# V projections, out-projection halves and the next group's projections issued through a work queue

## The diff under test

The V projections of tiles 1 to 3, the two halves of each output projection and the 18 projection blocks of the next group become entries of one first-in-first-out list `fq`. `pop` issues the next entry at fixed places of a turn: after `gamma1`, in the middle of `beta`, after `beta`, and after `alpha`. `need_v(t)` issues entries until tile t has its V. The rest is drained after turn 6. The last key and value rows go out through `f32a` in place of `f32c`.

```diff
--- before.py
+++ after.py
@@ -762,8 +762,8 @@
         for kk in range(8):
             K.tt(w_out_sb[:, kk, :], w_out_sb[:, kk, :], gabc[:, :], ALU.mult, [wM_r, gabc_r], [wM_r])
 
-    def out_proj(t0, np_, xres_tile, xres_r, gate, gate_r, folded=False):
-        for half in range(2):
+    def out_proj(t0, np_, xres_tile, xres_r, gate, gate_r, folded=False, halves=(0, 1)):
+        for half in halves:
             pp, pp_r = nps()
             for m in range(4):
                 K.mm(pp[0:np_, :], oT[:, m, t0:t0 + np_], w_out_sb[:, m, half * 512:(half + 1) * 512], m == 0, False,
@@ -821,7 +821,7 @@
         project_fm(TM, *cs_b[0])
         for g in range(NG):
             chk("m2")
-            for t in range(4):
+            def vproj_a(t, g=g):
                 pv, pv_r = nps()
                 for kk in range(8):
                     K.mm(pv[:, 0:128], hT[:, kk, t * 128:(t + 1) * 128], w_in_sb[:, kk, 2304:2432], kk == 0, kk == 7,
@@ -830,8 +830,8 @@
                     K.cp(Vp[:, 1 + t, :, hp, hp * 64:(hp + 1) * 64],
                          pv[:, 0:128].rearrange("p (v e) -> p v e", v=2), [pv_r], [Vp_r])
                 if g == NG - 1 and t == 3:
-                    K.cp(f32c[:, 0:128], pv[:, 0:128], [pv_r], [f32c_r])
-                    K.dma(SP, wv_p[l], f32c[:, 0:128], [f32c_r], [out_r], f32c_r)
+                    K.cp(f32a[:, 0:128], pv[:, 0:128], [pv_r], [f32a_r])
+                    K.dma(SP, wv_p[l], f32a[:, 0:128], [f32a_r], [out_r], f32a_r)
                     pk, pk_r = nps()
                     for kk in range(8):
                         K.mm(pk[:, 0:256], hT[:, kk, 384:512], w_in_sb[:, kk, 512:768], kk == 0, kk == 7,
@@ -839,11 +839,35 @@
                     K.cp(f32b[:, 0:128].rearrange("p (v e) -> p v e", v=2),
                          pk[:, 0:256].rearrange("p (v e) -> p v e", v=2)[:, :, 0:64], [pk_r], [f32b_r])
                     K.dma(SP, wk_p[l], f32b[:, 0:128], [f32b_r], [out_r], f32b_r)
+
+            def vproj_b(t):
                 pw, pw_r = nps()
                 for kk in range(8):
                     K.mm(pw[:, :], hT[:, kk, t * 128:(t + 1) * 128], w_in_sb[:, kk, 2432:2944], kk == 0, kk == 7,
                          [hT_r, wM_r], [pw_r])
                 K.cp(vr[:, t, :], pw[:, :], [pw_r], [vr_r])
+
+            vproj_a(0)
+            vproj_b(0)
+            fq = []
+            vdone = [True, False, False, False]
+            for t in (1, 2, 3):
+                fq.append(("va", t, (lambda t=t: vproj_a(t))))
+                fq.append(("vb", t, (lambda t=t: vproj_b(t))))
+
+            def pop(n=1):
+                for _ in range(n):
+                    if not fq:
+                        return
+                    kind, t_, fn = fq.pop(0)
+                    fn()
+                    if kind == "vb":
+                        vdone[t_] = True
+
+            def need_v(t_):
+                while not vdone[t_]:
+                    pop()
+
             chk("m3")
             if g + 1 < NG:
                 ncomp(g + 1, [0, 1])
@@ -868,29 +892,55 @@
                                    Sbf_b[1 - ci], Sbf_b[ci])
 
             def beta(t):
+                need_v(t)
                 ret_pre(rst[t])
                 att_pv(ast[t])
+                pop()
                 ret_mid(rst[t])
 
             def gamma1(t):
                 ret_back(rst[t])
 
-            def gamma2(t, g=g):
+            def gamma2_a(t, g=g):
                 row = g * TM + t * 128
                 sl = 2 + (t % 2)
                 K.dma(SP, xt[sl][:], xin[row:row + 128, :], rd(row // 128), [xt_r[sl]], xt_r[sl])
-                out_proj(t * 128, 128, xt[sl], xt_r[sl], gabc, gabc_r, folded=True)
+                out_proj(t * 128, 128, xt[sl], xt_r[sl], gabc, gabc_r, folded=True, halves=(0,))
+
+            def gamma2_b(t, g=g):
+                row = g * TM + t * 128
+                sl = 2 + (t % 2)
+                out_proj(t * 128, 128, xt[sl], xt_r[sl], gabc, gabc_r, folded=True, halves=(1,))
                 K.dma(PL, xout[row:row + 128, :], xt[sl][:], [xt_r[sl]], [xout_r[row // 128]], xt_r[sl])
 
+            pendq = {"p": None}
+
+            def qblock(blk, ncs):
+                def run():
+                    newp = proj_block(blk, TM, *ncs)
+                    if pendq["p"] is not None:
+                        rot_finish(pendq["p"])
+                    pendq["p"] = newp
+                return run
+
             for i in range(7):
+                if 0 <= i - 3 < 4:
+                    fq.append(("g2", i - 3, (lambda t=i - 3: gamma2_a(t))))
+                    fq.append(("g2", i - 3, (lambda t=i - 3: gamma2_b(t))))
+                if g + 1 < NG and i in (5, 6):
+                    ncs = cs_b[(g + 1) % 2]
+                    order = [0, 1, 2, 3, 10, 11, 12, 13] if i == 5 else [6, 7, 8, 9, 4, 5, 14, 15, 16, 17]
+                    for blk in order:
+                        fq.append(("pj", blk, qblock(blk, ncs)))
                 if 0 <= i - 2 < 4:
                     gamma1(i - 2)
+                pop()
                 if 0 <= i - 1 < 4:
                     beta(i - 1)
+                pop()
                 if i < 4:
                     alpha(i)
-                if 0 <= i - 3 < 4:
-                    gamma2(i - 3)
+                pop(2 if len(fq) > 4 else 1)
                 if i == 2 and g + 1 < NG:
                     ncomp(g + 1, [2, 3])
                     if g + 2 < NG:
@@ -901,13 +951,12 @@
                     if g + 1 < NG:
                         load_cs(g + 1)
                         transpose_mod([0, 1, 2, 3], 128, 0, bsel_prompt)
-                if g + 1 < NG:
-                    ncs = cs_b[(g + 1) % 2]
-                    if i == 5:
-                        proj_blocks([0, 1, 2, 3, 10, 11, 12, 13], TM, *ncs)
-                    if i == 6:
-                        proj_blocks([6, 7, 8, 9, 4, 5, 14, 15, 16, 17], TM, *ncs)
                 chk(f"L{i}")
+            while fq:
+                pop()
+            if pendq["p"] is not None:
+                rot_finish(pendq["p"])
+                pendq["p"] = None
             chk("m5")
         K.dma(SP, st_p[l], S[:], [S_r], [out_r], S_r)
```

## What the kernel has to compute

```python
h = modulate(xp, g_mix[l], sh1p, sc1p)
qa, ka, va, qr, kr, vr, gr = project(h, w_in[l], pos_p)          # D=1024 -> 2816 columns
ao = window_attention_prompt(qa, ka, va, att_sinks[l], rel_bias)  # 8 heads of 64
ro, st = retention_prompt(qr, kr, vr)                             # 4 heads of 128, state carried on
# merge_heads:
r = ret_o * lax.rsqrt(jnp.mean(ret_o * ret_o, axis=-1, keepdims=True) + EPS)
r = r.reshape(bsz, seq, RET_V_W).astype(gr.dtype) * jax.nn.silu(gr)
mixed = jnp.concatenate([att_o.astype(gr.dtype), r], axis=-1)
xp = xp + ga1p[:, None, :] * jnp.einsum('bse,ed->bsd', mixed, w_out)
```

## Baseline

| What | Before |
|---|---|
| Median of 3 runs | 16157.67 us |
| Profiled execution, its own time | 16158.2 us |
| Its span (slowest core; the cores are 16132.0 to 16156.8) | 16156.8 us |
| TensorE matmuls busy | 13610.8 us, 84% |
| VectorE busy | 6260.9 us, 39% |
| ScalarE busy | 6217.9 us, 38% |
| Mixing phase, 2000 to 2800 us: TensorE busy, granted clock | 658.86 of 800 us, 0.87 |
| MLP phase, 4400 to 6400 us: TensorE busy, granted clock | 1881.59 of 2000 us, 0.99 |
| One group, 2004.9 to 2117.4 us: TensorE busy, granted clock | 90.71 of 112.50 us, 0.89 |

### Its profile

How to read it: one execution, slowest core, us unless ns; L and a number is a source line. 1 busy time by engine, 2 the same in 40 slices (tenths; PEclk the granted TensorE clock), 3 DMA queues, 4 the chain that set the end, 5 groups by cost and what they waited for, 6 DMA issues and landing times.

```text
span 16156.8 us, 264785 instructions; the slowest of 8 cores (16132.0 to 16156.8 us)
## 1 busy us (share of the span) xinstructions
PE 13610.8 (84%) x92498; PEld 8285.3 (51%) x92498; DVE 6260.9 (39%) x11373; ACT 6217.9 (38%) x13556; POOL 405.6 (3%) x724
## 2 busy tenths in 40 slices
PE   3888888886799999999948888888858999999998
PEld 1444444443566666666624444444435666666665
DVE  2444444443233333333324444444433333333333
ACT  1444444443233333333314444444433333333333
POOL 0000000000000000000000000000000000000000
PEclk6888888887899999999968888888879999999999
DMA  5111111112201000010041111111122101001010
GB/s 98 59 58 61 57 62 54 63 59 61 62 34 36 35 35 36 34 38 34 31 90 63 55 62 58 59 60 58 62 64 54 38 33 37 35 35 38 32 38 28
DMA packets 282883, 809.99 MB, mean 50 GB/s; under 512 B 39084, under 2 KB 97492, under 8 KB 279016
## 3 DMA queue, kind: packets, MB, share of 16 engines
q0 software_dynamic: 153600, 365.54, 8.1%
q1 hardware_dynamic: 127976, 427.51, 7.9%
HBM read 612.74 MB, written 277.14 MB: 55 GB/s over the span
## 4 chain that ended last, share of the span: by engine, by line
PE 74%; ACT 11%; DVE 5%; DMA 4%; issue 4%; ACTq 0%; DVEq 0%; SPq 0%; POOL 0%; POOLq 0%
PE psf L158 73%; ACT hT L174 4%; ACT f32b L174 3%; ACT arena L174 2%; DVE arena L178 2%; ACT f32a L174 1%; DVE f32a L178 1%; PE psb L163 1%; DMA arena<-w_in_p 1%; DMA aux<-w_ada 1%; DMA arena<-w_up_p 1%; ACT xsb L174 1%; DMA arena<-w_down_p 1%; DVE S L178 1%; DVE aux L178 0%
## 5 line engine op out<-in xcount | busy, mean ns | idle before, releaser
L158 PE MATMUL psf<-hT,arena 128*128 128x256 bf16 (+2 forms) x42784 | 5719.3, 295 | 149.8 <-DMA arena<-w_up_p 116.0
L158 PEld LDWEIGHTS psf<-hT,arena 128*128 128x128 bf16 x42784 | 4146.0, 98 | 1653.9 <-issue 177.5
L158 PE MATMUL psf<-arena,aux 128*128 128x512 bf16 x16512 | 3714.7, 387 | 241.2 <-DVE aux L178 184.4
L158 PE MATMUL psf<-arena 128*128 128x128 bf16 (+3 forms) x16768 | 2504.8, 300 | 1081.4 <-DVE arena L178 833.5
L158 PEld LDWEIGHTS psf<-arena,aux 128*128 128x128 bf16 x16512 | 1632.6, 100 | 2241.2 <-issue 416.3
L158 PEld LDWEIGHTS psf<-arena 128*128 128x128 bf16 (+2 forms) x16768 | 1353.1, 110 | 2206.6 <-issue 1923.3
L174 ACT ACTIVATE arena<-psf 128x512 bf16<-128x512 f32 (+2 forms) x2372 | 1367.9, 583 | 2360.8 <-PE psf L158 2138.7
L174 ACT ACTIVATE f32a<-psf 128x256 f32<-128x256 f32 (+2 forms) x2344 | 945.3, 403 | 2211.6 <-PE psf L158 2059.2
L174 ACT ACTIVATE hT<-psb,mfm,AB 128x256 bf16<-128x256 bf16 (+2 forms) x1664 | 1022.9, 615 | 1933.0 <-PE psb L163 1793.4
L178 DVE TENSOR_TENSOR f32c<-psf,gabc 128x512 f32<-128x512 f32 x512 | 354.0, 691 | 2707.6 <-PE psf L158 2017.7
L178 DVE TENSOR_TENSOR aux<-f32a 128x256 bf16<-128x256 f32 (+1 forms) x2080 | 877.6, 422 | 919.5 <-ACT f32a L174 867.0
(11 more groups left out here) (74 smaller groups left out, 6052.9 us busy)
## 6 DMA issues: line engine op xcount, KB each, us to landing
xt<-xsc SPq DMA_DIRECT2D x512, 512.0 KB, 3.3
xsc<-xt POOLq DMA_DIRECT2D x384, 512.0 KB, 2.9
xt<-xp SPq DMA_DIRECT2D x256, 512.0 KB, 4.6
y_p<-xt POOLq DMA_DIRECT2D x128, 512.0 KB, 2.9
aux<-w_ada POOLq DMA_DIRECT2D x24, 1024.0 KB, 11.3
arena<-w_up_p POOLq DMA_DIRECT2D x16, 1024.0 KB, 9.2
arena<-w_down_p POOLq DMA_DIRECT2D x8, 2048.0 KB, 14.7
arena<-w_in_p POOLq DMA_DIRECT2D x10, 1024.0 KB, 9.7
```

What stands on the lines that cost most here:

```text
L158: self.op(self.pe, lambda: nc.tensor.matmul(out, lhsT=lhsT, rhs=rhs, start=start, stop=stop), reads, writes, signal)
```

## Timing with the edit

Slower: a run takes 5.3% more time than it did.

The changed kernel takes 17019.34 us (median of 8 runs, 17014.69 to 17032.83) against 16164.01 us (8 runs) for the kernel before: ratio 1.0529, 95% interval 1.0518 to 1.0541. It is slower by 855 us, which over 64 groups is 13.4 us a group. The profiled execution has a span of 17013.2 us. In some executions the four cores of one die run at a lower clock and take up to 3% longer; a ratio in this document leaves the slowest of these out, on both sides, and is taken against the kernel before timed on the same chip, so it can differ a little from the quotient of two medians.

What follows compares the result with a forecast made beforehand. TensorE was taken to set the pace, held up by short ScalarE and VectorE chains. Terms of -2.5 + 1.0 + 1.6 + 2.5 + 1.0 gave some +3.6 us a group, taken as +3, times 64 = 190 us: 16350 us, range 16100 to 16560.

Steps and rivals of the forecast that it cites:

- Its own terms: Per group: -2.5 + 1.0 + 1.6 + 2.5 + 1.0, some +3.6 us; the prediction took about +3.
- the second half, inside beta: Turns 3 and 4: no wait of its own predicted; attention times V was placed behind turn 3's stall.
- its other case: Turns 3 and 4: halves inside beta remove waits before retention products, clock stays up; 16000 us; chance of faster 0.18.
- The first half's wait: Behind gamma1, waiting for `mx`: turn 3 stands about 7.7 us in place of 6.75, turn 4 4.3 in place of 2.7.
- forecast price of 2.6 us: Turns 3 and 4: the sum's terms +1.0 and +1.6 us a group for the first halves' waits on `mx`.
- The V projections: Turn 1: tiles 2 and 3 cover waits, mainly 1.59 us; with a rotary flush saved in turn 6, about 2.5 us a group.
- The clock: More work falls into low-clock stretches, like the one after the 4.54 us wait: 2 to 3 us a group lost.
- The transposes: They follow the state update directly: about 1 us more a group.
- turn 5 would keep its wait: Turn 5 keeps its wait of 3.55 us, the same dependence on `mx`.

## Afterwards

### Why the prediction was wrong

The forecast had the direction (slower) and one of two mechanisms, but 16350 us, range 16100 to 16560, against 17019.34: it expected 3 us a group and 13.4 came. (Its own terms add up to 3.6, which is 16390 us; it took 3 without saying why.)

**The main cause.** The first half of an output projection was put right behind gamma1 (retention norm and gate), which writes `mx`, and the second half inside beta, right behind the attention product, which writes `oT`. Both halves read `mx` and `oT` of an older row tile, but the kernel's records cover whole tiles, so each half waits for the step that has just been issued. With the halves alone put back at the end of the turn, the kernel took 16152.02 us, the time of before (ratio 0.9988, 0.9973 to 1.0003). With the halves left in place, and a record for each row tile of their two inputs, `oT` and `mx`, it took 15947.39 us, ratio 0.985 (0.9824 to 0.9875). So what costs is the place together with the records, not the list as such: without those records the change costs 855 us, and with them in both kernels 130 to 210 (medians and shortest runs). Of the two inputs, a record per tile of `oT` alone recovered 438 us and one of `mx` alone 774 us.

**The step that failed: the second half, inside beta, was given no wait.** The prediction said that in turns 3 and 4 the first half waits for `mx` from the gamma1 just issued, 7.7 and 4.3 us. The trace has 6.15 and 2.58 in the group read closely, and 5.06 to 6.91 and 2.58 to 3.38 over 2600 us. But it let the second half, in the middle of beta, run without a wait, and in its other case even cover others. That half reads `oT`, and the attention result issued just before it writes `oT` of another tile. It waited 3.51 us in turn 3 and 3.52 in turn 4, 7 us a group, each time ahead of the retention products. In all, TensorE waits 15.8 us in turns 3 and 4, where 12.0 were forecast and 9.4 stood before. A record per tile of `oT` took the 3.5 us waits away and gave 438 us, 6.8 us a group. The prediction followed the newest writer for one input of the output projection and not for the other.

**The first half's wait.** The mechanism was right and the waits were set too high. For turn 4 the prediction took the 5.5 us that pass in turn 2 from gamma1's first matmul, the ones-matmul, to `mx`, less 1.0 for the four matmuls on `oT` that cover it, and wrote 4.3. Turn 4's own rows in the kernel before, that matmul on TensorE and the gate product on VectorE, give 3.4 and so a wait of 2.4, and 2.58 came:

```profile
2054.53 0.38 PE L158 MATMUL psf<-arena,cstb 128*128 128x512 bf16 x1
...
2057.23 0.69 DVE L178 TENSOR_TENSOR arena<-f32a,arena 128x512 bf16<-128x512 f32 x1
```

Yet the dependence on `mx` was worth more than its forecast price of 2.6 us: the record per tile of `mx` gave 774 us, 12.1 us a group. About 3.2 of these are the wait of turn 5, which the kernel before has as well, and part is clock, whose mean went from 0.891 to 0.913.

**The V projections.** The prediction gave a gain of 2.5 us a group for V projections in turn 1 together with one flush of the rotary chain saved in turn 6. The wait of 1.59 us in turn 1 did go, and so did one of 0.73 us in turn 6. But the scores listed V as an input, V's copies stand on VectorE behind the normalisation, and so the scores waited 2.65 us in turn 0 and 1.32 in turn 1 for copies, where the kernel before has no such wait. From the start of the V projections to gamma1 of turn 3 the changed kernel takes 34.1 us against 30.3, a mean over nine groups of each; 1.0 us of the difference is idle time and 2.7 are slower matmuls. In the changed kernel with the halves put back, taking V out of the scores' inputs moved the ratio from 0.9988 to 0.975 (0.9685 to 0.9814). So this step failed too: a gain of some 2 us was forecast and 3.7 us were lost.

**The clock.** The prediction took 2 to 3 us a group for more work that falls to the lower clock, as behind the longest wait of turn 3. Over the whole kernel it was 4.6. In nine groups of each kernel, 1.9 us fell between gamma1 of turn 3 and the transposes, about what was forecast, and 2.7 in turns 0 to 2, where the forecast had a gain and no loss of clock.

**The transposes and turn 5.** One us was forecast for the transposes that follow the state update directly. From their start to the projections one group takes 16.9 us against 15.3, but over nine groups the stretch from the transposes to the next V projections takes 52.3 us against 52.4, so on balance nothing was lost there. That turn 5 would keep its wait held: 3.17 us against 3.55.

**Where the hoped gain is.** The Trainium skill ("Perfetto Trace Analysis", Optimization Strategy) says that interleaving regimes limited by different engines may improve performance. In this case the trace bears it out only in part: fillers removed waits on the exponentials (101.9 us to 19.5 in a stretch of 2600 us), and the same fillers brought larger ones. The kernel before, given only the records per tile and no list, took 15819.15 us, ratio 0.9728 (0.9625 to 0.9831); with the list and the same records it took 15947.39 us, ratio 0.985 (0.9824 to 0.9875). The time was in the records; the list added nothing that these runs show. Why it did not is only partly shown: in turn 3 VectorE stands 6.15 us at the first half's residual addition for a load, ahead of what the retention products need (a wait of 7.49 us). That load stands in its queue behind two others that wait for the normalisation. An earlier load was not tried.

### What to carry to other kernels

Before moving a piece of work up as a filler, list every tile it reads and find for each one the newest writer in the new order, as the code that sets the waits sees it; a record for a whole tile turns a new neighbour's write into a wait. Do the same for the work that the filler leaves behind: here the scores had V among their inputs, though they read only keys. Look also at the engine that finishes the filler: its result stands in line in program order in front of the critical chain, and if it needs a load, the chain waits for that load. When waits repeat behind such records, split the records first; here that alone gave 2.7% (interval 1.7 to 3.8%) and made the reordering needless.

### What the runs showed that was not expected

Cutting one of two waits can make the other longer and still pay. With `mx` cut, turn 3 had one wait of 12.35 us in the group read, in place of 6.15 and 3.51, yet the kernel was 774 us faster than with both, more than cutting `oT` alone gave (438 us). The wait of turn 5 went with it, and the mean granted clock rose from 0.891 to 0.913; how the 774 us divide between the two was not separated.

A change in waits costs or gives more than their length. Over the whole kernel 8.8 us a group of idle time came with 4.6 us of slower matmuls. The clock need not be lost where the longest waits are: over nine groups 2.7 us of it fell in turns 0 to 2, where the idle time grew by only 1.0 us, and 1.9 us between gamma1 of turn 3 and the transposes of turn 4, where it grew by 8.0.
